# Hybrid layer on one core: the first tile's expert rows gathered as 8 tokens by 16 experts and multiplied in four column tiles

**Profiler page.** The page is one execution under the profiler, slowest core; times in us unless marked ns, Lnnn a source line. Parts: engine busy times, 40 slices in busy tenths (PEclk is TensorE's granted clock), DMA queues, the critical chain, the costliest instruction groups (busy, mean ns, idle before and its releaser), DMA issues.

```text
span 2008.7 us, 18796 instructions
## 1 busy us (share of the span) xinstructions
PE 1770.1 (88%) x6283; PEld 1122.4 (56%) x6283; DVE 1368.9 (68%) x2191; ACT 574.5 (29%) x1037; POOL 1040.7 (52%) x643
## 2 busy tenths in 40 slices
PE   7999999999999999875565578898887899999996
PEld 6888888888888898622222233344333554444442
DVE  5463453233334338999889887787888888888956
ACT  5445464345543520210111132233313740000001
POOL 5443343444332413575555565465555668877732
PEclk9999999999999999887778899999998899999999
DMA  8986454665555679999999999999999999999997
GB/s 211 241 177 148 142 189 152 192 196 180 169 164 173 204 263 403 384 411 420 418 419 417 402 420 419 414 413 414 403 415 391 401 369 408 409 414 386 409 421 308
DMA packets 157641, 647.28 MB, mean 322 GB/s; under 512 B 25894, under 2 KB 31086, under 8 KB 95598
## 3 DMA queue, kind: packets, MB, share of 16 engines
q0 software_dynamic: 73728, 450.98, 55.2%
q1 hardware_dynamic: 83824, 195.16, 30.9%
HBM read 729.91 MB, written 2.10 MB: 364 GB/s over the span
## 4 chain that ended last, share of the span: by engine, by line
PE 52%; DMA 18%; DVE 13%; issue 9%; POOL 7%; POOLq 0%; ACT 0%; DVEq 0%; SPq 0%; ACTq 0%
DMA u_ring<-in_peer_u_dram,idx 10%; PE acc L1583 10%; PE acc L1585 10%; PE acc L1584 10%; PE misc L1967 8%; PE acc L1967 8%; DMA u_high<-in_peer_u_dram,idx 3%; DVE u_ring L1425 3%; DMA u_mid<-in_peer_u_dram,idx 3%; DVE u_ring L1423 3%; POOL u_ring L595 3%; POOL v_high L602 1%; POOL u_mid L595 1%; DVE u_mid L1425 1%; DVE u_mid L1423 1%
## 5 line engine op out<-in xcount | busy, mean ns | idle before, releaser
L553 POOL TENSOR_TENSOR w_lo<-raw,w_hi 128x1024 fp32r<-128x1024 f32 x112 | 276.3, 2467 | 421.0 <-ACT w_hi L677 420.7
L1583 PE MATMUL acc<-w_hi,t_hi 128*128 128x512 f32 x896 | 355.0, 396 | 0.0
L1585 PE MATMUL acc<-w_hi,t_lo 128*128 128x512 f32 x896 | 349.3, 390 | 0.0
L1584 PE MATMUL acc<-w_lo,t_hi 128*128 128x512 f32 x896 | 348.9, 389 | 0.0
L1025 DVE TENSOR_TENSOR w_lo<-raw,w_hi 128x1024 fp32r<-128x1024 f32 x112 | 158.4, 1415 | 265.7 <-ACT w_hi L677 265.6
L595 POOL DMA_INDIRECT u_ring<-in_peer_u_dram,idx x160 | 210.2, 1314 | 249.0 <-DVE dots L1425 195.1
L677 ACT ACTIVATE w_hi<-raw 128x1024 fp32r<-128x1024 f32 x224 | 237.0, 1059 | 330.8 <-PE acc L1585 281.1
L1932 PE MATMUL misc<-v_high,diag 128*128 128x512 f32 x368 | 203.7, 705 | 87.0 <-DMA v_high<-in_peer_v_dram,idx 84.2
L1932 PE MATMUL misc<-v_low,diag 128*128 128x512 f32 x368 | 191.7, 670 | 79.1 <-DMA v_low<-in_peer_v_dram,idx 79.1
L1423 DVE CUSTOM_DVE_ANT_0 u_ring<-u_ring,hn 128x1024 f32<-128x1024 f32 x160 | 195.8, 1224 | 72.5 <-DMA u_ring<-in_peer_u_dram,idx 65.8
L1425 DVE CUSTOM_DVE_ANT_0 u_ring<-u_ring,hn 128x1024 f32<-128x1024 f32 x160 | 195.3, 1221 | 0.0
(11 more groups left out here) (286 smaller groups left out, 2433.4 us busy)
## 6 DMA issues: line engine op xcount, KB each, us to landing
u_ring<-in_peer_v_dram SPq DMA_DIRECT2D x48, 1024.0 KB, 8.9
raw<-in_w_in_dram SPq DMA_DIRECT2D x64, 512.0 KB, 7.0
raw<-in_xattn_wk_dram SPq DMA_DIRECT2D x32, 512.0 KB, 4.6
raw<-in_xattn_wv_dram SPq DMA_DIRECT2D x32, 512.0 KB, 3.9
raw<-in_w_out_dram SPq DMA_DIRECT2D x32, 512.0 KB, 4.7
raw<-in_xattn_wq_dram SPq DMA_DIRECT2D x32, 512.0 KB, 4.9
raw<-in_xattn_wo_dram SPq DMA_DIRECT2D x32, 512.0 KB, 4.8
praw<-in_peer_wq_dram SPq DMA_DIRECT2D x24, 512.0 KB, 8.6
```

What stands on the lines that cost most here:

```text
L553: nc.gpsimd.tensor_tensor(w_lo[:, j % RING, :, :], raw[:, j % RING, :, :], w_hi[:, j % RING, :, :].bitcast(F32), ALU.subtract).then_inc(lo ...
L1583: nc.tensor.matmul(o, xh, w_hi[:, s, kk, :], start=first, stop=False)
L1584: nc.tensor.matmul(o, xh, w_lo[:, s, kk, :], start=False, stop=False)
L1585: ins = nc.tensor.matmul(o, xl, w_hi[:, s, kk, :], start=False, stop=last)
```

**Starting point.**

| | us |
|---|---|
| time, median of 3 runs | 2016.08 (2014.46 to 2018.14) |
| span of the profiled execution | 2008.7 |
| TensorE busy | 1770.1 (88%) |
| VectorE busy | 1368.9 (68%) |
| ScalarE busy | 574.5 (29%) |
| GpSimd busy | 1040.7 (52%) |
| gathers (q0): 450.98 MB | 55.2% of 16 DMA engines |
| other loads and stores (q1): 195.16 MB | 30.9% of 16 DMA engines |

**Computes.**

```python
def peer_ffn(h, w_query, sub_keys, expert_u, expert_v):
    q = (h @ w_query).reshape(B, S, PEER_HEADS, 2, PEER_HALF)          # 8 heads
    scores = jnp.einsum('bshcd,hckd->bshck', q, sub_keys)              # 128 keys each
    s_top, i_top = lax.top_k(scores, PEER_TOPK)                        # 16 of 128, twice
    cand = s_top[..., 0, :, None] + s_top[..., 1, None, :]
    ...
    best, pos = lax.top_k(cand, PEER_TOPK)                             # 16 experts per head
    gate = jax.nn.softmax(best, axis=-1)
    ...
    u = jnp.take(expert_u, ic, axis=0)                                 # rows of 2048
    act = jax.nn.gelu(jnp.einsum('ckd,cd->ck', u, xc), approximate=False)
    vv = jnp.take(expert_v, ic, axis=0)
    return jnp.einsum('ck,ckd->cd', gc * act, vv)                      # added to h
```

**Patch.** Value rows of tile 0 are laid out differently. Gather j of a head now holds tokens 8j to 8j+7 with all 16 experts of each, one per partition. For this, VectorE masks the list of experts (`pick_experts`), TensorE turns it with one product (`turn_experts`), and VectorE copies the turned list (`take_experts`) before GpSimd's first gather of the head. The weights go the same way (`pick_weights`, `turn_weights`, `copy_blocks`) and become 16 blocks of 128 x 32, which take the place of the diagonals. `take_values` multiplies one block by four column parts of the rows, each into another quarter of the partitions of one bank. The residual `h` of tile 0 is added by 16 products of the identity. The sum thus stands in another layout; before the dense tiles write `misc`, ScalarE copies it to `stage` and 16 transfers (1 MB in all) put it into `got`. The first two dense tiles of tile 1 are done ahead of those of tile 0, ScalarE handles the last queries ahead of the first GELU, and late slots 11 and 7 are filled after ten others. In the diff, empty lines, semaphore names and context are cut.

```diff
--- before.py
+++ after.py
...
     ident = put("ident", [P, P], F32)
+    at_mask = small[0]
     mask = put("mask", [P, 2 * P], F32)
+    pick = put("pick", [P, 2, P], F32, at_mask)
     zeros = put("zeros", [P, CW], BF16)
+    at_junk = small[0]
     junk = put("junk", [P, 2, CW], BF16)
+    EIGHT, QUARTER = P // TOP, P // 4
+    spread = put("spread", [P, TOP, QUARTER], F32, at_junk)
+    eighth = put("eighth", [P, TOP], F32)
+    within = put("within", [P, EIGHT], F32)
+    rows_at = put("rows_at", [P, PH, TOP], U32)
+    blocks = put("blocks", [P, 2, TOP, QUARTER], F32, at_f + 16 * KB)
+    stage = put("stage", [P, 4, CW], F32, at_t2)
+    got = put("got", [P, D], F32, at_h)
     NG = 4 * KT + PW // P
...
+        late_landed = v_landed[:4] + [v_landed[6], u_landed[0], u_landed[6], u_landed[2], u_landed[3], v_landed[4], u_landed[1], v_landed[5]]
...
+        def blocks_before(n):
+            return (n + 6) // TOP if n == 0 or n % TOP == TOP - 6 and n + 6 < TILE0 else None
+        def picked_in(g):
+            return next(p for p in range(2, GROUPS) for n in v_share(p) if blocks_before(n) == g) - 1
...
-        AT_FIRST = (11, 7, 6, 0, 1, 2, 3, 9, 8, 5, 10, 11, 7, 6)
+        AT_FIRST = (6, 0, 1, 2, 3, 9, 8, 5, 10, 11, 7, 6)
         NARROW = 102
...
-            return sum(late_slot(i) == late_slot(m) for i in range(m + 1))
+            landed = late_landed[late_slot(m)]
+            before = (sum(v_landed[v_index(n)] is landed for n in range(TILE0))
+                      + sum(u_landed[u_index(n)] is landed for n in range(GROUPS * TOP)))
+            return before + sum(late_slot(i) == late_slot(m) for i in range(m + 1))
...
+            pool.wait_ge(squares, 3 * 4 * TT)
+            step(nc.gpsimd.memset(spread[:, :, :], 0.0))
+            quads = spread[:, :, :].rearrange("p (a b) c -> p a b c", a=4)
+            step(nc.gpsimd.affine_select(out=quads, in_=quads, compare_op=ALU.not_equal, fill=1.0,
+                                         base=0, pattern=[[-QUARTER, 4], [0, 4], [-1, QUARTER]], channel_multiplier=1))
+            step(nc.gpsimd.affine_select(out=quads, in_=quads, compare_op=ALU.is_ge, fill=0.0,
+                                         base=0, pattern=[[0, 4], [-EIGHT, 4], [1, QUARTER]], channel_multiplier=0))
+            nc.gpsimd.affine_select(out=quads, in_=quads, compare_op=ALU.is_ge, fill=0.0,
+                                    base=EIGHT - 1, pattern=[[0, 4], [EIGHT, 4], [-1, QUARTER]], channel_multiplier=0).then_inc(spread_made, 1)
...
+                at = rows_at[:, n // TOP, n % TOP:n % TOP + 1] if n < TILE0 else idx[:, n // TOP, n % TOP:n % TOP + 1]
                 last = FROM * KEYS - 1 if n // TOP < GROUPS - WHOLE else KEYS * KEYS - 1
...
                     out=row, out_offset=None, in_=v_rows,
-                    in_offset=bass.IndirectOffsetOnAxis(ap=idx[:, n // TOP, n % TOP:n % TOP + 1], axis=0),
+                    in_offset=bass.IndirectOffsetOnAxis(ap=at, axis=0),
                     bounds_check=last, oob_is_err=False).then_inc(landed, 16)
...
                 before, i = v_before(n), v_index(n)
+                if n % TOP == 0:
+                    pool.wait_ge(rows_listed, n // TOP + 1)
                 if before is not None:
...
                     pool.wait_ge(routed, GROUPS)
+                    pool.wait_ge(v_used, TILE0)
+                elif slot == 7:
+                    pool.wait_ge(got_landed, 16 * 16)
                 elif slot == 9:
...
-                    pool.wait_ge(dot_done, last_dot({6: 6, 7: 4, 8: 3}[slot]) + 1)
+                    pool.wait_ge(dot_done, last_dot({6: 6, 8: 3}[slot]) + 1)
                 gather_v(TILE0 + m, v_slot(slot), late_landed[slot])
...
-            def diagonals(ns):
+            def copy_blocks(g):
+                act.wait_ge(blocks_turned, g + 1)
+                if g >= 2:
+                    act.wait_ge(v_used, (g - 1) * TOP)
+                nc.scalar.activation(blocks[:, g % 2, :, :], acc[:, 1, 1, :].rearrange("p (a b) -> p a b", a=TOP), ACT.Copy).then_inc(blocks_ready, 1)
+            def copy_before(ns):
                 for n in ns:
-                    act.wait_ge(wts_ready, n // TOP + 1)
-                    if n >= 4:
-                        act.wait_ge(v_used, n - 3)
-                    nc.scalar.activation(diag[:, n % 4, :], ident[:, :], ACT.Copy,
-                                         scale=low_wts[:, n // TOP, n % TOP:n % TOP + 1]).then_inc(diag_ready, 1)
+                    if blocks_before(n) is not None:
+                        copy_blocks(blocks_before(n))
...
                 for k in range(TOP):
-                    diagonals(share[taken(p, k):taken(p, k + 1)])
+                    copy_before(share[taken(p, k):taken(p, k + 1)])
                     if k == 2 and p in (PH, GROUPS - WHOLE):
...
             peer_scores(3)
+            evacuate_queries(items - 1)
+            peer_scores(items)
             gelu(0, 0, 0)
             gate_exp(2)
-            evacuate_queries(items - 1)
-            peer_scores(items)
-            diagonals(v_share(1))
+            copy_before(v_share(1))
             gelu(1, 1, 0)
...
             nc.scalar.activation(warm[:, :], zeros[:, 0:1], ACT.Sqrt).then_inc(table_ready, 1)
+            act.wait_ge(v_used, TILE0)
+            for half in range(2):
+                nc.scalar.activation(stage[:, 2 * half:2 * half + 2, :], misc[:, 2 * half:2 * half + 2, :], ACT.Copy).then_inc(low_staged, 1)
+            act.wait_ge(low_staged, 2)
+            for i in range(4):
+                for j in range(4):
+                    nc.scalar.dma_start(got[i * QUARTER:(i + 1) * QUARTER, j * CW:(j + 1) * CW],
+                                        stage[j * QUARTER:(j + 1) * QUARTER, i, :]).then_inc(got_landed, 16)
             act.wait_ge(wts_ready, GROUPS)
...
+            def pick_experts(g):
+                dve.wait_ge(routed, g + 1)
+                if g:
+                    dve.wait_ge(experts_turned, g)
+                nc.vector.tensor_tensor(pick[:, 0, :].rearrange("p (r k) -> p r k", k=TOP), within[:, :].unsqueeze(2).to_broadcast([P, EIGHT, TOP]),
+                                        idx[:, g, :].unsqueeze(1).to_broadcast([P, EIGHT, TOP]), ALU.mult).then_inc(experts_picked, 1)
+            def take_experts(g):
+                dve.wait_ge(experts_turned, g + 1)
+                nc.vector.tensor_copy(rows_at[:, g, :], acc[:, 1, 0, 3 * P:3 * P + TOP]).then_inc(rows_listed, 1)
+            def pick_weights(g):
+                dve.wait_ge(wts_ready, g + 1)
+                if g:
+                    dve.wait_ge(blocks_turned, g)
+                nc.vector.tensor_tensor(pick[:, 1, :].rearrange("p (r k) -> p r k", k=TOP), within[:, :].unsqueeze(2).to_broadcast([P, EIGHT, TOP]),
+                                        low_wts[:, g, :].unsqueeze(1).to_broadcast([P, EIGHT, TOP]), ALU.mult).then_inc(weights_picked, 1)
...
                         route_experts(g + 1)
+                        if g + 1 < PH:
+                            pick_experts(g + 1)
+                    if k == 4 and 1 < g < PH:
+                        take_experts(g)
+                    for i in range(1, PH):
+                        if k == 13 and picked_in(i) == g:
+                            pick_weights(i)
                     if k == 12 and more:
...
                 dve.wait_ge(y_done, 1)
+                dve.wait_ge(got_landed, 16 * 16)
                 for i in range(4):
                     cols = slice(i * CW, (i + 1) * CW)
-                    nc.vector.tensor_tensor(y_sum[:, 0, cols], misc[:, i, :], h[:, 0, cols], ALU.add).then_inc(y_added, 1)
+                    nc.vector.tensor_tensor(y_sum[:, 0, cols], misc[:, i, :], got[:, cols], ALU.add).then_inc(y_added, 1)
...
             route(1)
+            dve.wait_ge(spread_made, 1)
+            nc.vector.tensor_reduce(eighth[:, :], spread[:, :, :], AX.X, ALU.add)
+            step(nc.vector.tensor_reduce(within[:, :], spread[:, :, :].rearrange("p a b -> p (a b)").rearrange("p (x r) -> p r x", r=EIGHT), AX.X, ALU.add))
+            pick_experts(0)
             dot_products(0, 0, 0, range(8, TOP))
...
             gates(1)
-            dot_products(1, 1, 0, range(0, 8))
+            dot_products(1, 1, 0, range(0, 3))
+            take_experts(0)
+            pick_experts(1)
+            dot_products(1, 1, 0, range(3, 8))
             weights(0)
+            pick_weights(0)
             dot_products(1, 1, 0, range(8, 9))
...
             route_experts(2)
+            take_experts(1)
+            pick_experts(2)
             dot_products(1, 1, 0, range(13, 15))
...
+            def turn_experts(g):
+                pe.wait_ge(experts_picked, g + 1)
+                if g:
+                    pe.wait_ge(rows_listed, g)
+                nc.tensor.matmul(acc[:, 1, 0, 3 * P:3 * P + TOP], pick[:, 0, :], eighth[:, :], start=True, stop=True).then_inc(experts_turned, 1)
+            def turn_weights(g):
```

(47 more changed lines are left out.)

**Predicted.** The prediction took the kernel to be bound by its 16 DMA engines (420 GB/s) from the first gathers to the end. It summed 2016 + 23 + 3.5 - 3 to about 2039 us, between 2026 and 2047 us 8 times in 10.

**After the run.** New time over old: 1.0102, so slower.

| | before | after |
|---|---|---|
| median of the runs beside each other | 2015.76 us (2014.46 to 2018.14) | 2037.32 us (2035.97 to 2038.08) |
| span of the profiled execution | 2008.7 | 2034.4 |
| TensorE busy | 1770.1 | 1557.4 (77%) |

The ratio is 1.0102, with a 95% interval from 1.0087 to 1.0117. By the medians the change costs 21.6 us. The prediction said 2039 us, in a range from 2026 to 2047.

A forecast was written before the change was run, and what follows sets the result against it.

The forecast's parts named there:

- a new wait of VectorE: After three dot products of the second group, VectorE waits from 811 to about 841 us for the turned list: +23 us.
- That the lost time isn't made up: From the restart after VectorE's wait to the end, the DMA engines are full, so the +23 us stays.
- the gathers in flight cover the part that was not lost: During VectorE's wait, four gathers in flight cover some 10 us; the DMA engines then starve for about 20 us.
- TensorE's saved work lies nearly all off the path: In the gather stage, less TensorE work on tile 0's values gains almost nothing, since the DMA engines bound it.
- the quarter: Four column tiles at once bring one tile of values on TensorE from 3.52 us to an estimated quarter.
- The 3 us that the prediction gave to a freer TensorE: Ahead of the dense tiles, where the DMA share sags to 0.92, a freer TensorE may give back about 3 us.
- the prediction's rival: Value slots free sooner raise the gather rate over 800 us, repaying the wait: about 2013 us; faster 0.05, within 0.2% 0.06.
- The same rows are still gathered: In the gather stage the change reads the same rows, so nearly all saved TensorE work lies off the path.
- Relaying the sum for 2.5 us and the two later slots for 1: Moving tile 0's 1 MB sum takes 2.5 us at 420 GB/s; filling late slots 11 and 7 later costs perhaps 1.
- 23 + 3.5 - 3: Over the whole kernel: early wait 23, relaying and later slots 3.5, less 3 for a freer TensorE, on 2016 us.

**Why the prediction was right about the time, and wrong about some of its terms.**

**The main cause, right.** The prediction said that a new wait of VectorE, for a list that TensorE turns only after the last queries, stops the gathers for some 30 us and costs 23 us. That is the main cause of the slowdown: a wait of VectorE for TensorE, during which the DMA engines starve. With the wait removed (the list turned inside the last query item) the changed kernel took 2011.6 us instead of 2037.3; the wait alone, put into the kernel before, raised its time from 2015.7 to 2039.2 us, a ratio of 1.012 (1.0098 to 1.0142). In the changed kernel VectorE stood for 27.3 us, until 841.3 us, where about 841 was forecast, and the DMA share between 820 and 850 us was 0.17.

**That the lost time isn't made up, right.** The prediction called the DMA engines full from the gathers to the end. In the kernel before their share is 1.01 from 900 to 1400 us and lower in places later on (0.92 at 1625 to 1650 us, 0.80 in the last 58 us), so there was little room to catch up. In the kernel before, the wait alone made VectorE stand for 29.6 us, which moved the last dot product of the `u` rows by 26.3 us and the end by 23.5 us. That the gathers in flight cover the part that was not lost, as the prediction had it, fits: in the changed kernel VectorE stops at 815 us, the DMA share is still 0.98 between 800 and 820 us, and 0.17 from 820 to 850 us.

**TensorE's saved work lies nearly all off the path, right, and more so than forecast.** Four column tiles brought the products of one gather of values from 3.52 us to 1.04 us at the full clock (the quarter would be 0.88), and TensorE's busy time fell by 213 us. By the Trainium skill, "TensorE: Matmul & The Clock Gate", Part 3 on packing small matmuls, three column tiles with 512 columns gain 2.38 times; this case's four gain 3.4 times, so they do run together here. On the time this had no effect clear of the noise: with three quarters of these products left out of the kernel before, the ratio was 0.9991 (0.9981 to 1.0002). The 3 us that the prediction gave to a freer TensorE at the end of the gathers were not seen either: in that run the last dot product came 1.2 us later than before, and the DMA share between 1600 and 1650 us was 0.94, where it was 0.95. So the prediction's rival, that value slots which come free sooner raise the rate of gathers, falls too. A gain of the size that it needed was there, but from another cause, the next one.

**"The same rows are still gathered", and so no gain, wrong.** This step of the prediction took equal bytes for equal time. The changed kernel took 2006.2 us with both of its added waits lightened (the list turned inside the last query item, the late slot that needs the relaid sum filled ten places later). With nothing else undone but the order of rows, it took 2026.1 us: the order of 8 tokens by 16 experts is worth 19 us by the ratios to before (1.0049 against 0.9953). Between 1300 and 1500 us the mean share hardly shows it, as it reads 1.01 with the old order and 1.02 with the new, but the rate went from 411 and 408 GB/s up to 418 and 419. Between 1500 and 1650 us the share shows it too, 0.96 against 1.01, with 379 against 406 GB/s. Why the order matters is not shown. A likely mechanism is that the 16 DMA engines get uneven shares of the rows. Rows of experts with a first key of 80 or more are skipped, 37% of tile 0's. In the old order partition p always holds a row of token p, so whichever engine serves the partition of a token that skips little does so in all 128 gathers. By the Trainium skill, "DMA: Bandwidth & Descriptors", the descriptor swizzle, a transfer over 128 partitions goes to engine 8 * (partition >> 6) + ((partition >> 2) & 7), eight partitions each. Counted over this input's routing by that rule, the busiest engine moves 702 rows against a mean of 648 in the old order and 667 in the new one, 35 rows of 8 KB less, or an estimated 11 us at 26 GB/s, a sixteenth of 419. The direction agrees with the runs, the size doesn't: 19 us were measured. No view here shows single engines, so the mechanism is argued and not shown, and whether the rest comes from unevenness within a head, or from which rows are near each other in memory, stays open.

**Relaying the sum for 2.5 us and the two later slots for 1, far too small.** The changed kernel has to put tile 0's sum back into token order with 16 transfers, and one slot of the late gathers waits for them. GpSimd issues in program order, and its wait for the relaid sum held up all later gathers for 25.5 us, so that the DMA share fell to 0.82 at 1675 to 1700 us. Filling that slot as 21st instead of 11th gave 5.4 us, and leaving out the 16 transfers and the waits on them 5.9 us more: 11.3 us together against 3.5 forecast. The prediction counted the bytes (1 MB) and not who waits for their landing: issuing them took 10.4 us, and the last one then 15.5 us to land.

**The sum.** 23 + 3.5 - 3 was forecast. The runs give about +25.7 for the early wait, +11.3 for the relaying and the wait for it, and -19.4 for the order of the rows, which makes +17.6; the measured difference is +21.6. The missing 4 us stay open: each ratio here is known to 2 to 4 us either way, and no run took back the later start of the late gathers or the new order of the first dense tiles by itself. The total was right to 2 us by luck. Against the forecast, the order of the rows took 16 us more off than the 3 us forecast for a freer TensorE; 8 us more for the relaying, 3 us more for the early wait (though put alone into the kernel before, the wait cost 23.5 us, close to the forecast 23) and the open 4 us stood against it.

**What to carry to other kernels.**

When a new producer is put on an engine that works in order, look at what that engine has still to do before it, and at which buffers the waiting engine holds meanwhile: here one product of 0.4 us behind the last queries brought the DMA share down to 0.17 over 30 us. With full queues and equal bytes the order in which rows are gathered can still be worth a percent, so try more than one order, above all where some rows are skipped; that it is the spread over partitions which counts is argued here and not shown. The price of a transfer in a full stage is more than its bytes where an engine that issues other transfers waits for its landing: 1 MB, counted at 2.5 us, cost 11 us here.

**What the runs showed of the hardware that was not expected.**

- Between 1400 and 1500 us all transfers together moved 408 GB/s at a DMA share of 1.01, and 419 GB/s at 1.02 with the value rows gathered in the other order.
- With a quarter of the value work, TensorE's granted clock was 0.50 to 0.53 from 900 to 1500 us, where it had been 0.79 to 0.97, both in the changed kernel and in the kernel before with three of four products left out. In the latter it didn't lengthen the kernel (ratio 0.9991). Sixteen scatter products went from 1.99 to 3.65 us in the changed kernel, and in the dense tiles the clock was back at 1.00 from 1675 us on.
- Sixteen transfers of 64 KB between partitions took ScalarE's queue 10.4 us to issue, and the last one 15.5 us to land, while the rate of all transfers was 338 GB/s at share 1.01 (1650 to 1675 us), against 407 GB/s at 1.00 in the same stretch of the kernel before.
